# Cutting the projection weights of a hybrid layer by rows instead of by columns

**Profiler page.** One profiled execution on the slowest core, in us unless ns is written; L12 is line 12 of the kernel. 1 busy time (PEld: TensorE's weight loads), 2 busy tenths in 40 slices (PEclk: granted clock), 3 DMA queues, 4 the chain that ended last, 5 costly groups with the idle time before them and its releaser, 6 DMA issues.

```text
span 1804.9 us, 16904 instructions
## 1 busy us (share of the span) xinstructions
PE 1455.9 (81%) x4706; PEld 790.5 (44%) x4706; DVE 1425.8 (79%) x3039; ACT 634.0 (35%) x1935; POOL 806.3 (45%) x667
## 2 busy tenths in 40 slices
PE   6799796666675652886969988999998788999997
PEld 5485344333342212644735655433334555433332
DVE  1277788999898779689998989996668988766665
ACT  4335633322222221330147776221115666311112
POOL 2023234577776667668734444222223554322220
PEclk9899898888886785988989999999998888999998
DMA  9489999999999999999988989999998999999996
GB/s 355 153 329 409 405 364 403 336 407 397 402 397 407 378 415 384 389 340 391 385 311 321 355 330 371 417 417 417 416 417 347 362 371 365 387 417 417 417 417 257
DMA packets 146478, 675.75 MB, mean 374 GB/s; under 512 B 15216, under 2 KB 15472, under 8 KB 97232
## 3 DMA queue, kind: packets, MB, share of 16 engines
q0 software_dynamic: 92832, 538.39, 75.6%
q1 hardware_dynamic: 50496, 132.68, 19.1%
q10 hardware_dynamic: 3056, 3.61, 0.6%
HBM read 671.61 MB, written 3.01 MB: 374 GB/s over the span
## 4 chain that ended last, share of the span: by engine, by line
PE 32%; DMA 28%; DVE 17%; issue 8%; ACT 8%; POOL 7%; ACTq 0%; DVEq 0%; SPq 0%; POOLq 0%
DMA arena<-experts 19%; PE accY L1497 9%; DMA ring<-experts,idc 8%; PE pb L1482 8%; POOL ring L624 6%; PE pb L1302 4%; DVE ring L924 3%; DVE ring L913 3%; PE pb L1471 3%; ACT arena L1227 2%; PE pb L1311 2%; PE pq L1428 2%; DVE arena L973 2%; DVE arena L975 1%; PE pb L1320 1%
## 5 line engine op out<-in xcount | busy, mean ns | idle before, releaser
L622 POOL DMA_INDIRECT ring<-experts,idc x384 | 467.3, 1217 | 842.0 <-DVE xt L933 374.1
L913 DVE CUSTOM_DVE_ANT_0 ring<-ring,h 128x1024 f32<-128x1024 f32 x384 | 466.0, 1221 | 197.3 <-DMA ring<-experts,idc 196.2
L1497 PE MATMUL accY<-ring,diag 128*128 128x512 f32 x792 | 452.1, 707 | 202.6 <-ACT diag L1213 202.5
L1482 PE MATMUL pb<-arena 128*128 128x512 f32 x1024 | 472.7, 607 | 19.8 <-DMA arena<-experts 13.2
L624 POOL DMA_INDIRECT ring<-experts,idc x256 | 328.7, 1284 | 111.8 <-issue 74.5
L1202 ACT ACTIVATE ge<-zt 128x1 f32<-128x1 f32 x384 | 76.4, 199 | 767.6 <-DVE zt L913 766.1
L1497 PEld LDWEIGHTS accY<-ring,diag 128*128 128x128 f32 x792 | 158.2, 217 | 410.5 <-ACT diag L1213 276.3
L1482 PEld LDWEIGHTS pb<-arena 128*128 128x128 f32 x1024 | 186.1, 191 | 304.8 <-issue 197.3
L933 DVE SCALAR_TENSOR_TENSOR xt<-ring,coef,xt 128x1024 f32<-128x1024 f32 x186 | 238.2, 1281 | 13.1 <-ACT coef L1206 13.0
L924 DVE CUSTOM_DVE_ANT_0 ring<-ring,arena 128x1024 f32<-128x1024 f32 x128 | 153.3, 1221 | 8.6 <-DMA ring<-experts,idc 7.5
L1227 ACT ACTIVATE arena<-arena,qT 128x64 f32<-128x64 f32 x512 | 129.1, 334 | 83.4 <-DVE arena L975 83.4
(11 more groups left out here) (178 smaller groups left out, 1080.1 us busy)
## 6 DMA issues: line engine op xcount, KB each, us to landing
arena<-experts SPq DMA_DIRECT2D x128, 512.0 KB, 15.1
arena<-w_q SPq DMA_DIRECT2D x12, 2048.0 KB, 19.7
arena<-w_in SPq DMA_DIRECT2D x11, 2048.0 KB, 21.8
ring<-experts,idc POOLq DMA_INDIRECT x640, 9.2
arena<-w_out SPq DMA_DIRECT2D x4, 2048.0 KB, 20.7
ring<-w_out SPq DMA_DIRECT2D x2, 2048.0 KB, 20.0
xt<-x_all SPq DMA_DIRECT2D x5, 512.0 KB, 13.5
y_all<-xt ACTq DMA_DIRECT2D x5, 512.0 KB, 3.5
```

The lines of the kernel that those rows point to most:

```text
L622: nc.gpsimd.indirect_dma_start(ring[:, at // 2], None, experts, index).then_inc(gat[at], 16)
L913: V.tensor_tensor_reduce(out=half(g), in0=half(g), in1=h2[:], scale=1.0, scalar=0.0, op0=ALU.mult, op1=ALU.add, accum_out=zt[:, s % 8:s % ...
L1482: ins = T.matmul(pb[:, 2 * j + k], cm[:, i, j * P:(j + 1) * P], vring[:, n % VRING, k * 512:(k + 1) * 512], start=i == 0, stop=i == BLOCKS ...
L1497: ins = T.matmul(accY[:, j], diag[:, (n - 1) % DIAGS], ring[:, place, D + j * 512:D + (j + 1) * 512], start=first, stop=final)
```

**Starting point.**

| what | us |
| --- | --- |
| time, median of three runs | 1807.57 (1798.82 to 1817.49) |
| the profiled execution's own time | 1806.61 |
| its span | 1804.9 |
| PE busy | 1455.9 (81%) |
| DVE busy | 1425.8 (79%) |
| DMA, mean over the span | 374 GB/s, 675.75 MB |
| DMA, first of 40 slices | 355 GB/s |
| DMA, most of the late dense slices | 417 GB/s |
| chain that ended last | PE 32%, DMA 28%, DVE 17% |

**Computes.**

```python
h = rmsnorm(x, g_mix)
z = h @ w_in                      # columns: u, v, xb, gate, 512 each
u, v = gelu(z[..., :512]), rmsnorm(gelu(z[..., 512:1024]), g_v)
xb, gate = z[..., 1024:1536], z[..., 1536:]
ya = u * spatial_mix(v)
yb = rg_lru(causal_conv(xb)) * gelu(gate)
x = x + concat([rmsnorm(ya), rmsnorm(yb)]) @ w_out
q = rmsnorm(x) @ w_q              # 8 heads x 256
# scores against two key tables, top 16 of each, top 16 of the sums -> eidx, g
coef = g * gelu(u_tab[eidx] . x)
x = x + sum(coef * v_tab[eidx])
```

**Change tried.** The four pieces of `w_in` were XB, GATE, VV and UU: 512 columns by all 1024 rows each. They become REC0 and REC1 (the 1024 columns of xb and gate; rows 0 to 511, and rows 512 to 1023), and MIX0 and MIX1 (the same for the columns of u and v). The two pieces of `w_out`, once 512 columns by all rows, become 512 rows by all 1024 columns. A piece still has 2 MB; an unbroken run of a row in it has 4 KB in place of 2 KB. The pieces of `w_q` stay as they were. A product that sums over all rows now waits for both pieces of its pair before it begins, and the two pieces of a pair are counted as free together.

```diff
-XB, GATE, VV, UU, OUT0, OUT1, WQ0 = 0, 1, 2, 3, 4, 5, 6
+REC0, REC1, MIX0, MIX1, OUT0, OUT1, WQ0 = 0, 1, 2, 3, 4, 5, 6
 PIECES = 10
-PIECE_START = {4: XB, 6: GATE, 10: VV, 13: UU, 20: OUT0, 24: OUT1}
-PIECE_END = {5: XB, 7: GATE, 11: VV, 14: UU, 23: OUT0, 25: OUT1}
+PIECE_START = {4: (REC0, REC1), 10: (MIX0, MIX1), 20: (OUT0, OUT1)}
+PIECE_END = {7: (REC0, REC1), 14: (MIX0, MIX1), 25: (OUT0, OUT1)}
+
+XB, GATE, VV, UU = (REC0, 0), (REC0, PW), (MIX0, PW), (MIX0, 0)
...
+            rows_of = slice(k % 2 * HC, k % 2 * HC + HC)
             if k >= OUT0:
-                return w_out_v[:, :, (k - OUT0) * PW:(k - OUT0 + 1) * PW]
-            a = {XB: 2 * PW, GATE: 3 * PW, VV: PW, UU: 0}[k]
-            return w_in_v[:, :, a:a + PW]
+                return w_out_v[:, rows_of]
+            a = 2 * PW if k < MIX0 else 0
+            return w_in_v[:, rows_of, a:a + 2 * PW]
...
                     if j < OUT0:
-                        sp.wait_ge(piece_done, 4 * old + j + 1)
+                        sp.wait_ge(cols_done, 4 * old + (2 if j < MIX0 else 4))
                     elif j < WQ0:
-                        sp.wait_ge(out_done, OUT_BASE[old] + (j - OUT0 + 1) * len(FRONTS[old]))
+                        sp.wait_ge(out_done, OUT_BASE[old + 1])
...
             def by_token(f, k, j):
-                wt = piece(f, k)
+                first, at = k
+                wts = [piece(f, first), piece(f, first + 1)]
                 b = BANK[f]["v" if k == VV else "u"]
                 for c in range(DC):
-                    ins = T.matmul(pb[:, b + j], hT[:, c, j * P:(j + 1) * P], wt[:, c], start=c == 0,
-                                   stop=c == DC - 1)
+                    ins = T.matmul(pb[:, b + j], hT[:, c, j * P:(j + 1) * P], wts[c // HC][:, c % HC, at:at + PW],
+                                   start=c == 0, stop=c == DC - 1)
...
             def out_a(f, h, j):
-                wt = piece(f, OUT0 + h)
+                wt = piece(f, OUT0)
...
             def out_b(f, h, j):
-                wt = piece_place(f, OUT0 + h)
+                wt = piece(f, OUT1)
```

More of the change, by code:

```diff
@@ L218, in piece_edges @@
             _, f, p = item
[L219 to L222, removed]
+            for k in PIECE_START.get(p, ()):
+                first.append((f, k))
+            for k in PIECE_END.get(p, ()):
+                done[f, k] = len(done) + 1
         if item[0] == "II" and item[1] < 2:
@@ L409, in hybrid_layer @@
         hTv_done = sem("hTv_done")
-        piece_done = sem("piece_done")
+        cols_done = sem("cols_done")
         copied = sem("copied")
@@ L481, in piece_rows @@
                 return w_q_v[:, :, (k - WQ0) * PW:(k - WQ0 + 1) * PW]
+            rows_of = slice(k % 2 * HC, k % 2 * HC + HC)
             if k >= OUT0:
-                return w_out_v[:, :, (k - OUT0) * PW:(k - OUT0 + 1) * PW]
-            a = {XB: 2 * PW, GATE: 3 * PW, VV: PW, UU: 0}[k]
-            return w_in_v[:, :, a:a + PW]
+                return w_out_v[:, rows_of]
+            a = 2 * PW if k < MIX0 else 0
+            return w_in_v[:, rows_of, a:a + 2 * PW]
         def piece_place(f, k):
             b = BUFFER[f, k][0]
+            r = 2 * (b - WBUFS)
             if b < WBUFS:
-                return wbuf[:, b]
-            r = 2 * (b - WBUFS)
-            return ring[:, r:r + 2].rearrange("p r n -> p (r n)").rearrange("p (c n) -> p c n", c=DC)
+                flat = wbuf[:, b].rearrange("p c n -> p (c n)")
+            else:
+                flat = ring[:, r:r + 2].rearrange("p r n -> p (r n)")
+            return flat.rearrange("p (c n) -> p c n", c=DC if k >= WQ0 else HC)
         def width(f):
@@ L566, in _ @@
                     load_x(3)
-                if (f, k) == (2, VV):
+                if (f, k) == (2, MIX0):
                     load_x(4)
@@ L1074, in front @@
                 if p == 6:
-                    a.wait_ge(piece_done, 4 * f + XB + 1)
+                    a.wait_ge(cols_done, 4 * f + 1)
                     if f == 0:
@@ L1093, in front @@
                 if p == 8:
-                    a.wait_ge(piece_done, 4 * f + GATE + 1)
+                    a.wait_ge(cols_done, 4 * f + 2)
                     n = HC * w
@@ L1100, in front @@
                 if p == 12:
-                    a.wait_ge(piece_done, 4 * f + VV + 1)
+                    a.wait_ge(cols_done, 4 * f + 3)
                     for j in js:
@@ L1126, in front @@
                 if p == 15:
-                    a.wait_ge(piece_done, 4 * f + UU + 1)
+                    a.wait_ge(cols_done, 4 * f + 4)
                     for j in js:
@@ L1301, in by_channel @@
                     for c in range(DC):
-                        ins = T.matmul(pflat[:, o:o + w], wt[:, c, m * P:(m + 1) * P], hT[:, c, 0:w], start=c == 0,
-                                       stop=c == DC - 1)
+                        ins = T.matmul(pflat[:, o:o + w], wts[c // HC][:, c % HC, at + m * P:at + (m + 1) * P],
+                                       hT[:, c, 0:w], start=c == 0, stop=c == DC - 1)
                 if half:
-                    ins.then_inc(piece_done, 1)
+                    ins.then_inc(cols_done, 1)
@@ L1313, in by_token @@
                 if j == len(FRONTS[f]) - 1:
-                    ins.then_inc(piece_done, 1)
+                    ins.then_inc(cols_done, 1)
             def out_a(f, h, j):
-                wt = piece(f, OUT0 + h)
+                wt = piece(f, OUT0)
                 w = width(f)
                 for c in range(HC):
-                    T.matmul(pb[:, out_bank(f, h, j)], vflat[:, c * w + j * P:c * w + (j + 1) * P], wt[:, c], start=c == 0,
-                             stop=c == HC - 1)
+                    T.matmul(pb[:, out_bank(f, h, j)], vflat[:, c * w + j * P:c * w + (j + 1) * P],
+                             wt[:, c, h * PW:(h + 1) * PW], start=c == 0, stop=c == HC - 1)
@@ L1323, in out_b @@
             def out_b(f, h, j):
-                wt = piece_place(f, OUT0 + h)
+                wt = piece(f, OUT1)
                 w = width(f)
                 for c in range(HC):
-                    ins = T.matmul(pb[:, out_bank(f, h, j) + 1], xc[:, c * w + j * P:c * w + (j + 1) * P], wt[:, HC + c],
-                                   start=c == 0, stop=c == HC - 1)
+                    ins = T.matmul(pb[:, out_bank(f, h, j) + 1], xc[:, c * w + j * P:c * w + (j + 1) * P],
+                                   wt[:, c, h * PW:(h + 1) * PW], start=c == 0, stop=c == HC - 1)
```

**Forecast.** PE's own order was taken as the bound where the change acts, with DMA near its limit for most of the span. 8 + 7 + 6 - 4 = 17 us, cut to 14, gave 1822 us, range 1798 to 1842.

**Outcome.** New time over old: 1.0167, so slower.

The changed kernel takes 1838.97 us (median of four runs, 1833.74 to 1842.88), beside 1811.68 us for the kernel before (median of four runs, the three given above and one more). The ratio is 1.0167, with a 95% interval of 1.0134 to 1.0200: about 30 us (24 to 36) slower. The profiled execution took 1833.74 us, with a span of 1832.0 us (before: 1806.61 and 1804.9).

The account below looks back on a forecast made before the run.

Parts of the forecast that it names:

- a second piece that is asked for late: Fronts 0 to 2: products need both pieces, the second loaded later against its use; 8 + 7 + 6 us lost.
- What a wait in front 2 costs: v of front 2: second piece's buffer released at 744.8, v starts 746.32; PE waits about 20 us, 6 counted as lost.
- Front 1: v of front 1: second piece's buffer is free only after gate; 7 to 15 us late, 7 counted as lost.
- Front 0: xb of front 0: second transfer lands near 26 us, PE begins at 16.65; 8 us of stall, some perhaps hidden.
- The gain of longer runs: 36 MB of `w_in` and `w_out`: 5 to 8 us of DMA time saved, about 4 where DMA sets the pace.
- The way to the other side: Whole kernel: quicker loads make stalls vanish within the slack of a DMA-bound schedule; the saving alone remains, about 1800 us.

**Why the prediction was right on the whole, and where its sizes were off.**

The prediction was 1822 us, with a range of 1798 to 1842 and slower by over 1% at 0.41. The time was 1838.97 us, within the range but 3 us from its upper end: the forecast loss was 14 us, the measured one, about twice that, 27 us by the medians and 30 us (24 to 36) by the ratio. The largest chance, 0.47, had gone to a change within 1%. The source of the loss was forecast rightly; that the time fell within the range it owes in part to a range 44 us wide.

The main cause is the one that it named, a second piece that is asked for late. Cut by rows, both buffers of xb and gate stay held until gate ends, so the second piece of u and v of front 2 (tiles 3 and 4) is issued at 751.88 us, and v, next in PE's order, waits 13.4 us for it. With u and v of front 2 alone put back by columns, the loss fell from 1.67% to 0.93% (0.63 to 1.24), by 13 us; with `w_in` of front 2 alone cut by rows, a kernel otherwise as before lost 12 us (7 to 16). Two other readings fell. With the old pieces of 512 columns under the new order and waits the kernel lost 38 us, so the layout is not the cause. With xb and gate of front 2 put back by columns, and u and v still needing both their pieces, the wait was gone, so it is the late release and not the need for two pieces.

**What a wait in front 2 costs.** This step failed. The prediction counted about 20 us of wait and 6 us of it lost, "gathers go on meanwhile and the ring holds a few". The wait was shorter, 13.4 us, and nearly all of it was lost: v began 20.7 us later than before, of which 10.1 us were there when front 2 began. The 10.6 us between are the wait less 3.0 us by which xb and gate ran shorter here (27.89 against 30.87 us), and the first query product of front 2 began 22.8 us later. The gathers went on only until the ring was full. DVE stood 23.1 us at the norm of v (7.7 before), POOL 19.1 us at the ring, and DMA fell to 172 GB/s for 15 us where the kernel before moved 364 to 402. DVE had waited there before the change too, and POOL at the ring up to 5.3 us at a time, which suggests that the ring had little slack left for a longer wait. PE's clock adds a little: in the 7 us before v began, with PE idle, the granted clock was 0.50, its lower level of 1.2 GHz, and v took 15.80 us instead of 13.90. The Trainium skill, in "TensorE: Matmul & The Clock Gate", section "What's actually happening", says that the clock is throttled by default and that activity releases it; the trace agrees with the 0.50 after the idle time.

**Front 1.** Counted at 7 to 15 us of wait for the second piece of v, by landings of 13.5 to 21.8 us, and 7 lost. The waits were shorter, 0.85 + 1.85 us on `w_in`, whose median landing in this stretch was now 8.7 us, and 3.31 us on a piece of `w_q` that is issued behind the late one, which the prediction had not seen. With `w_in` of front 1 alone by rows the kernel lost 9 us (5 to 12), so the size of the term stands, though not by the waits that it was worked out from.

**Front 0.** Counted at 8 us, of which quicker loads might hide 3. PE waited 6.21 us and began xb 4.3 us later (20.94 against 16.65 us); 4.2 us were left at the first query product, so this term came out. Its working does not add up: a second piece issued near 4 us and landing near 26 would have made PE wait 9 us. Near 4 us is where the second piece falls if the three share their 7.54 us of issue evenly, but the third alone took 6.33 of them; the second went out at 2.3 us and landed 21.8 us later, at 24.1. The kernel with 2 KB runs and the same waits did begin xb at 24.07 us; with 4 KB runs the piece was there by 20.9.

**The gain of longer runs.** Counted as 4 us off the sum, from 355 GB/s in the first of 40 slices against 417 in the late dense ones. But that slice takes in the first 10 us, at 264 GB/s; from 21 to 33 us the old pieces moved 387. The loads did get faster: from 10 to 21 us DMA moved 378 GB/s after the change and 362 before, and the median landing of `w_in` was 15.0 us, against 18.8 us with the same waits and 2 KB runs. The kernel with the same waits and 2 KB runs was 38 us (30 to 45) slower than before, and the change 30 us (24 to 36); the intervals overlap, so a gain in time is likely and not shown. In effect the faster loads shorten waits that only the change brings in. The Trainium skill, in "Perfetto Trace Analysis", section "DMA Optimizations", says that going from 2 KB to 4 KB transfers can raise throughput much; the trace agrees on the direction, with 378 against 362 GB/s, and the time of this kernel shows that what the longer runs gave was less than what the late pieces cost.

The way to the other side, that the stalls vanish within a DMA-bound schedule, did not come about. What stays open is a remainder: with rows kept only where no wait was seen, the kernel still lost 9 us (4.5 to 13), while its trace, of an execution of 1809.16 us that lost little, shows no wait on the weight pieces and the same starts as before within 1 us at the three steps compared. Whether `w_out`, freed and loaded as a pair, or the longer runs make it is not settled; the 12 us of front 2, the 9 us of front 1 and the 4 us by which front 0 is late add up to 25 us, and the whole is 24 to 36 us, so there is room for it and no need of it.

**What to carry to other kernels.**

Before a tile of weights is cut another way, write down for each piece when its buffer comes free and when its first use stands in the engine's order. A cut along the summed dimension makes a product need all its pieces and holds all of them until the last product, so with three buffers the second piece of the next pair is issued only when it is nearly wanted (here 1.7 us before PE was ready for it, with 15 us to landing). This kernel waits for both pieces before the first step of a product, though the first half of the sum needs only the first; to begin on that half was not tried. In a kernel with fixed orders on each engine, a wait on one engine is hidden only as long as the engines that free the buffers do not stand behind it themselves; look for the next in-order dependence before counting a wait as covered by work that goes on meanwhile.

**What the runs showed of the hardware that was not expected.**

Pieces with 4 KB runs were not only moved but, issued one behind the other, also issued faster: the first three pieces of 2 MB left the SP queue in 1.67 us against 7.54 us with 2 KB runs (of which the third took 6.33), while a piece issued alone took 0.37 us with either. The hardware queue's packets fell from 50,496 to 41,280 over the kernel.

A lone wait of 13.4 us on PE, from 753.6 to 767.0 us, showed as lost transfers only after it had ended: DMA moved 410 to 413 GB/s from 760 to 775 us, then 172 from 775 to 790 and 217 from 790 to 810.
